# Handing out the filling products of two mixings in pieces of four inner tiles instead of two

**Profile.** One profiled execution on the slowest core, in us unless ns is written; L12 is line 12 of the kernel. 1 busy time (PEld: TensorE's weight loads), 2 busy tenths in 40 slices (PEclk: granted clock), 3 DMA queues, 4 the chain that ended last, 5 costly groups with the idle time before them and its releaser, 6 DMA issues.

```text
span 3046.3 us, 42344 instructions
## 1 busy us (share of the span) xinstructions
PE 2966.3 (97%) x16912; PEld 2383.8 (78%) x16912; DVE 1584.2 (52%) x3162; ACT 1078.0 (35%) x1784; POOL 1405.2 (46%) x1805
## 2 busy tenths in 40 slices
PE   6998999999999999999999999999999999999999
PEld 5777878887888887767877778888877778888887
DVE  5776567566576416659835353333275774333310
ACT  4443333333322223323324433222355454332221
POOL 4553344344556554314323365555453334545554
PEclk9999999999999999999999999999999999999999
DMA  3211112112344431102112223223321112223232
GB/s 128 82 56 62 56 56 70 63 50 83 119 151 140 130 102 62 36 29 67 39 46 66 77 77 97 97 97 101 109 76 63 56 61 92 84 97 97 97 102 85
DMA packets 72069, 248.02 MB, mean 81 GB/s; under 512 B 8128, under 2 KB 8512, under 8 KB 71744
## 3 DMA queue, kind: packets, MB, share of 16 engines
q1 hardware_dynamic: 71872, 245.30, 25.1%
HBM read 243.18 MB, written 2.10 MB: 81 GB/s over the span
## 4 chain that ended last, share of the span: by engine, by line
PE 88%; DVE 9%; ACT 2%; issue 1%; POOL 0%; DMA 0%; SPq 0%; DVEq 0%; ACTq 0%
PE bank L1063 24%; PE bank L1065 23%; PE bank L1064 23%; PE bank L1097 3%; PE bank L1111 3%; PE bank L1542 1%; PE bank L1074 1%; PE bank L1560 1%; PE bank L1551 1%; DVE t L2162 1%; DVE sm L2160 1%; PE bank L1430 0%; PE bank L1103 0%; DVE t L1763 0%; PE bank L1463 0%
## 5 line engine op out<-in xcount | busy, mean ns | idle before, releaser
L2914 POOL TENSOR_TENSOR R<-W,R 128x256 fp32r<-128x256 f32 x1715 | 1298.7, 791 | 1528.9 <-ACT R L2524 1528.7
L1063 PE MATMUL bank<-u,R 128*128 128x512 f32 (+1 forms) x3440 | 1389.7, 404 | 13.4 <-DVE u L1719 3.2
L1065 PE MATMUL bank<-u,R 128*128 128x512 f32 (+1 forms) x3440 | 1346.5, 391 | 0.0
L1064 PE MATMUL bank<-u,R 128*128 128x512 f32 (+1 forms) x3440 | 1345.3, 391 | 0.0
L1063 PEld LDWEIGHTS bank<-u,R 128*128 128x128 f32 (+1 forms) x3440 | 647.9, 188 | 160.8 <-issue 11.0
L1065 PEld LDWEIGHTS bank<-u,R 128*128 128x128 f32 (+1 forms) x3440 | 647.0, 188 | 142.2 <-issue 0.6
L1064 PEld LDWEIGHTS bank<-u,R 128*128 128x128 f32 (+1 forms) x3440 | 648.6, 189 | 128.3 <-issue 5.0
L2524 ACT ACTIVATE R<-W 128x1024 fp32r<-128x1024 f32 (+2 forms) x452 | 451.4, 1005 | 138.8 <-PE bank L1065 131.3
L2554 ACT ACTIVATE u<-t 128x512 fp32r<-128x512 f32 x126 | 78.3, 630 | 309.7 <-DVE t L1741 249.3
L1752 DVE SCALAR_TENSOR_TENSOR X<-bank,X 128x512 f32<-128x512 f32 x32 | 22.1, 692 | 239.0 <-PE bank L1065 239.0
L1727 DVE TENSOR_TENSOR t<-bank,t 128x512 f32<-128x512 f32 x66 | 45.5, 689 | 174.3 <-PE bank L1065 164.4
(11 more groups left out here) (386 smaller groups left out, 2743.4 us busy)
## 6 DMA issues: line engine op xcount, KB each, us to landing
W<-in_in SPq DMA_DIRECT2D x48, 512.0 KB, 3.3
W<-in_ff_in SPq DMA_DIRECT2D x44, 512.0 KB, 3.3
W<-in_g_qkv SPq DMA_DIRECT2D x24, 512.0 KB, 3.3
W<-in_ada SPq DMA_DIRECT2D x24, 512.0 KB, 3.3
W<-in_f1g SPq DMA_DIRECT2D x22, 512.0 KB, 3.2
W<-in_f1u SPq DMA_DIRECT2D x22, 512.0 KB, 3.2
W<-in_f2g SPq DMA_DIRECT2D x22, 512.0 KB, 3.3
W<-in_f2u SPq DMA_DIRECT2D x22, 512.0 KB, 3.4
```

Source lines behind the costliest of these rows:

```text
L1063: e.matmul(b[0:cols, :], wh, hi, start=(k == 0), stop=False)
L1064: e.matmul(b[0:cols, :], wh, lo, start=False, stop=False)
L1065: i = e.matmul(b[0:cols, :], wl, hi, start=False, stop=(k == KT - 1))
L2914: i = e.tensor_tensor(R[q % NH][:, 1024 + a:1024 + b], W[p % NW][:, a:b], R[q % NH][:, a:b].bitcast(F32), SUB)
```

**Old kernel.**

| | before |
|---|---|
| time, median of 2 runs | 3050.11 us (3048.53 to 3051.68) |
| the profiled execution: time | 3048.14 us |
| the profiled execution: span | 3046.3 us |
| PE busy | 2966.3 us (97%), 16912 matmuls |
| PE weight loads | 2383.8 us (78%) |
| DVE / ACT / POOL busy | 1584.2 / 1078.0 / 1405.2 us |
| chain that ended last: share of PE | 88% |
| 300 to 400 us (mixing 1): PE busy | 97.84 us of 100 |
| 400 to 500 us (mixing 1): PE busy | 99.00 us of 100 |
| 1400 to 1500 us (mixing 2): PE busy | 97.75 us of 100 |
| 1500 to 1600 us (mixing 2): PE busy | 99.94 us of 100 |

**Computes.**

```python
def first_block(...):                  # mixing 1: Mamba2 and gated delta rule (GDN)
    proj = rmsnorm(x, norm_mix_w) @ w_in
    (ssm_z, ssm_xbc, ssm_dt, gdn_qkv, gdn_z, gdn_a, gdn_b, gate_ssm, gate_gdn) = split(proj)
    y_ssm = mamba2_mixer(...)          # chunked scan
    y_gdn = gdn_mixer(...)             # 8 heads: 64-token chunks, a triangular inverse each
    merged = sigmoid(gate_ssm) * (y_ssm @ w_proj_ssm) + sigmoid(gate_gdn) * (y_gdn @ w_proj_gdn)
    x = x + merged @ w_out
    ...                                # gated FFN, 1024 -> 2816 -> 1024
def hybrid_layer(x, c, ...):           # mixing 2: RWKV7 and sparse attention
    p = (rms_norm(x) * (1 + scale) + shift) @ w_in
    ya = (rwkv7_time_mix(pa, ...) * silu(ga)) @ w_a_out
    yb = (dsa_sparse_attention(...) * silu(gb)) @ w_b_out
    x = x + gate * ((sigmoid(gm_a) * ya + sigmoid(gm_b) * yb) @ w_o)
def third_block(...):                  # FFN, mixing 3 (gMLP and differential attention), FFN
    ...
```

**Patch.**

`CH = 2`, the number of inner tiles in a piece, becomes the function `piece`: four for the eleven products named in `LONG`, two for all others. The first six belong to mixing 1, the other five to mixing 2. The player in `weave` counts such a piece as twice as long, and counts the splits of the weight panels in the old unit. The arithmetic, the number of matmuls, the transfers and the code of each step stay as they are; what differs is the order of the program. In total the products of `LONG` have 904 inner tiles, so 452 pieces become 226.

```diff
-CH, AHEAD = 2, 2
+AHEAD = 2
+LONG = ("g_qkv", "g_z", "gate_s", "gate_g", "p_ssm", "p_gdn", "pa", "qkv2", "gb", "gm", "a_out")
+
+
+def piece(name):
+    return 4 if name in LONG else 2
+
@@ def tiles, def opens
-    return [("dense", name, j, c) for c in range(-(-WTS[name][1] // CH))] + list(after)
+    return [("dense", name, j, c) for c in range(-(-WTS[name][1] // piece(name)))] + list(after)
...
-    return ("dense", name, j, -(-WTS[name][1] // CH) - 1)
+    return ("dense", name, j, -(-WTS[name][1] // piece(name)) - 1)
@@ def weave
-        now["p"] = t + SEG["dense"][0][0][1]
+        now["p"] = t + SEG["dense"][0][0][1] * piece(s[1]) / 2
         end[s] = now["p"] + 0.2
-        count[0] += 1
-        if count[0] % 4 == 1:
+        had = count[0]
+        count[0] += piece(s[1]) // 2
+        if (count[0] + 3) // 4 != (had + 3) // 4:
             now["s"] = max(now["s"], t) + 1.05
             now["g"] = max(now["g"], now["s"]) + 2.7
@@ def dense
-                for k in range(CH * c, min(CH * c + CH, KT)):
+                for k in range(piece(name) * c, min(piece(name) * (c + 1), KT)):
```

More of the change, by code:

```diff
@@ L823, in first_of_panel @@
 def first_of_panel(s):
-    return s[0] == "dense" and s[3] * CH % 8 == 0 and s[2] % GROUP.get(s[1], 1) == 0
+    return s[0] == "dense" and s[3] * piece(s[1]) % 8 == 0 and s[2] % GROUP.get(s[1], 1) == 0
 def order_of_panels(steps):
-    panel = [panel_of(s[1], s[2], CH * s[3]) for e, s in steps if "p" in e and first_of_panel(s)]
+    panel = [panel_of(s[1], s[2], piece(s[1]) * s[3]) for e, s in steps if "p" in e and first_of_panel(s)]
     out, loads, done, n = [], [], 0, 0
```

**After the run.** Run time went up by 1.1%.

| | before | after |
|---|---|---|
| time, median of 2 runs | 3050.11 us (3048.53 to 3051.68) | 3090.22 us (3089.04 to 3091.41) |
| ratio after/before, 95% interval | | 1.0114 [1.0068, 1.0159] |
| profiled span | 3046.3 us | 3089.6 us |
| mean granted TensorE clock, as a share of 2.4 GHz | 0.990 | 0.980 |

The account below looks back on a forecast made before the run. The prediction took TensorE to bound the kernel in both mixings. Of 19 us for merged visits it counted half, 10 us less, with chain delays covered by fill, giving 3041 us, range 3020 to 3062 us.

Parts of the forecast that it names:

- TensorE bounds both mixings, and a delay of the chains costs nothing while fill is left: Both mixings: TensorE busy 98 to 100 us of every 100, so delaying a chain costs 0 us while filling products remain.
- A visit costs 0.17 us, and about 113 visits go away: TensorE's switches to chain work and back: 0.17 us each beside their matmuls, 113 merged away, 19 us; 10 us counted.
- About 75 us of fill are left when the chains of mixing 1 end: End of mixing 1: about 75 us of fill remain, enough to cover a chain longer by some 50 us.
- Each chain step waits 0.7 us more, some 50 us in all: Chain steps wait up to one longer piece, 0.7 us on the mean; the chain grows by some 50 us.
- The strongest way to a slower kernel: Mixing 2: chains outlast the fill, TensorE idles about 30 us beyond visit savings, 3070 us; slower by over 2%: 3%.

**Why the prediction was wrong.**

The prediction said 3041 us (3020 to 3062), 10 us faster; measured were 3090.22 us, 40 us slower.

**TensorE bounds both mixings, and a delay of the chains costs nothing while fill is left.** The first half held in the four stretches that it was read from (97.84 to 99.94 of 100 us); from 200 to 300 us, also in mixing 1, TensorE was busy for 87.68 us. The second half is a true sentence that was then used with a wrong stock of fill.

**A visit costs 0.17 us, and about 113 visits go away: 19 us, of which half was counted.** The price held (0.34 and 0.32 us at its two ends in the changed kernel). The count was a little high: there were 52 visits fewer in mixing 1, and in mixing 2 82 in place of 117, together 87 fewer, so about 15 us at that price. That is too small to matter beside the loss.

**About 75 us of fill are left when the chains of mixing 1 end.** This is the step that failed. The dense matmuls seen alone from 712 us on were taken for fill. They are p_gdn2 and w_out, which need the results of the chains. In the kernel before the last tile of the last filling product, p_gdn, started at 685.6 us and the last head's scan ended at 703.9 us: the chains already ended last, and the fill just sufficed. There was no slack in which a longer chain could hide.

**Each chain step waits 0.7 us more, some 50 us in all.** The size was fair: at the end of head 2's scan the delay was 62.7 us. What was not seen is where the time goes: TensorE doesn't idle in it, it runs fill. By the end of head 0's scan 46 more inner tiles of 0.70 us had been spent. That is borrowed from the last heads: with the change there is not one dense matmul from 575 to 600 us, where before there were 28 starts of a tile's first matmul, and TensorE is busy only 18.68 of 25 us from 650 us on. When eight more filling tiles (45 us of work) were given to both kernels, mixing 1 ended 40.3 us later with pieces of two and 23.1 us later with pieces of four: nearly half of the work took no time of its own, as the long pieces had left TensorE idle or at half clock. That is the main cause of the loss: **36.3 of the 43.3 us are lost in mixing 1, where the fill is spent early and TensorE then waits for the chains.** From the last input of head 0's inverse to the end of mixing 1, which took 29.7 us longer, TensorE stood idle for 23.5 us in place of 8.4; with the eight tiles more it was 15.7 us. It isn't peculiar to the tiles that the chains read: with long pieces in the other four products alone mixing 1 still ended 23.2 us late.

**The clock was not in the sum.** In that same part TensorE was granted 1.2 GHz for 34.1 us, against none before, in three stretches; in the 15.0 to 18.5 us ahead of each it had been idle for 1.9 to 2.2 us. If it was busy throughout them, they cost 17.1 us, the upper bound of the clock's part. The part lost 29.7 us and had saved about 9 us in visits, so at least 21 us are something else: 15.1 us of idle time, and 6 us or more that show neither as idle nor as half clock. That the lower clock follows from the waits is argued and not shown by itself; with eight filling tiles more it shrank to 10.2 us together with them. With long pieces in the four other products alone TensorE was idle for 24.0 us and at half clock for only 10.6 us, and the part still took 20.5 us longer, so the clock alone isn't the cause. Over the whole kernel it was at half clock for 61.5 us more, which bounds the clock's part at 31 of 43.3 us.

The Trainium skill, in "TensorE: Matmul & The Clock Gate", section "Terms", puts the penalty at the time spent throttled times the share of the clock that is taken away, which is half here. By that rule 39.3 us at half clock cost 19.6 us, an estimate; a kernel whose mixing 2 was the same program as before, but was at half clock for 39.3 us more in it (37.5 us of them in one stretch), took 18.3 us more there, so the trace agrees within 1.4 us.

**The strongest way to a slower kernel: the chains outlast the fill, 3070 us.** That was the right mechanism in the wrong mixing. It was looked for in mixing 2, since mixing 1 was thought to have fill to spare. Mixing 2 took 5.3 us more in the profiled run, with 12.9 us more at half clock, which can explain all of it; with long pieces in mixing 2 alone and as much time at half clock as before it took 1.0 us more, as 7.0 us more of idle time stood against some 6 us of visits saved. The sum of this case was also loose: 30 us beyond what the visits give back make 3080 us, not 3070.

**What stays open.** Ahead of the heads, where only the six g_qkv tiles of the fill changed, head 0's inverse starts 6.6 us later. With pieces of one in the six products of mixing 1 it was 7.0 us, with long pieces in g_qkv and g_z alone 5.0 us, and with long pieces in the four products of pure fill alone 2.7 us, though that kernel's program up to there is the same as before: so much is spread. These four had 13.6, 10.2, 10.2 and 3.4 us more at half clock in that part, worth 6.8, 5.1, 5.1 and 1.7 us at most. No run took this part by itself. The clock's share everywhere is a bound, not a measurement, since half clock and waits come together.

**What to carry to other kernels.**

Where independent work fills the gaps of a serial chain, the stock of it has to last until the chain ends. Before lengthening a piece, find the last start of the last true filler and compare it with the end of the chain; work that follows and needs the chain's result looks just like fill in a busy row. The piece length sets how fast the stock is spent for each step of the chain: here two inner tiles (1.6 us) let chains and fill end together, four starved the last heads, and one left fill over. The price of a switch, 0.17 us, was the smallest number in the matter.

**What the runs showed of the hardware.**

The granted clock has a lower level even in a kernel whose TensorE is busy 97% of the span. In one profiled run it stayed at half for 37.5 us in mixing 2, with TensorE shown busy in 37.00 of 37.00 us, nearly all of it small matmuls of the chains (only two dense inner tiles start in it), and in 25.00 of the 25.00 us ahead of it. Mixing 2 was the same program there as in the kernel before, where no such stretch stands. The Trainium skill, in "TensorE: Matmul & The Clock Gate", section "What's actually happening", says that the default state is throttled and that activity releases the throttle. The stretches behind waits in mixing 1 agree with that; this one, busy all through, does not by the profile's reckoning of busy, and here the measurement decides.

The clock of mixing 2 so moved the time by as much as half of this change (18.3 us) in a program whose mixing 2 hadn't changed, and the starts of stages in a trace told more than medians of a few runs.
